# A two-layer decoder trunk on one core: gathered rows looked up one step earlier, zero products moved, transposes of probabilities to another bank

**Profile.** One profiled execution on the slowest core, in us unless ns is written; L12 is line 12 of the kernel. 1 busy time (PEld: TensorE's weight loads), 2 busy tenths in 40 slices (PEclk: granted clock), 3 DMA queues, 4 the chain that ended last, 5 costly groups with the idle time before them and its releaser, 6 DMA issues.

```text
span 1540.4 us, 21339 instructions
## 1 busy us (share of the span) xinstructions
PE 1512.7 (98%) x7528; PEld 1246.1 (81%) x7528; DVE 1231.1 (80%) x1366; ACT 1082.8 (70%) x1327; POOL 63.4 (4%) x78
## 2 busy tenths in 40 slices
PE   9999999999999999999999999999999999999997
PEld 6878788887888877888888888888888888888886
DVE  5556655546457669999999999999999999999997
ACT  5655644445354568778878888888888888888886
POOL 5000000000000000000000000000000000000130
PEclk9999999999999999999999999999999999999999
DMA  9901645686430439999999999999999999999980
GB/s 344 319 0 55 219 164 180 203 300 222 164 110 1 174 128 355 393 389 382 378 379 361 389 381 375 382 379 374 383 374 369 388 377 363 389 369 380 391 344 28
DMA packets 203418, 448.96 MB, mean 291 GB/s; under 512 B 6346, under 2 KB 37156, under 8 KB 203300
## 3 DMA queue, kind: packets, MB, share of 16 engines
q1 hardware_dynamic: 199648, 431.93, 76.8%
q0 software_dynamic: 3280, 15.73, 2.6%
q10 hardware_dynamic: 436, 0.57, 0.1%
HBM read 442.45 MB, written 9.96 MB: 294 GB/s over the span
## 4 chain that ended last, share of the span: by engine, by line
PE 91%; DVE 3%; DMA 3%; ACT 2%; issue 1%; POOL 0%; POOLq 0%; ACTq 0%; DVEq 0%
PE ps L1392 18%; PE ps L1387 18%; PE ps L1389 18%; PE ps L753 8%; PE ps L756 8%; PE ps L761 8%; DMA h<-token_rows,row_of 3%; PE ps L928 2%; PE ps L1415 1%; PE ps L890 1%; PE ps L862 1%; PE ps L1175 1%; PE ps L723 1%; PE ps L936 1%; PE ps L1369 0%
## 5 line engine op out<-in xcount | busy, mean ns | idle before, releaser
L2592 DVE TENSOR_TENSOR w_lo<-ring,w_hi 128x1024 fp32r<-128x1024 f32 x672 | 810.5, 1224 | 57.2 <-ACT w_hi L1896 18.1
L1896 ACT ACTIVATE w_hi<-ring 128x1024 fp32r<-128x1024 f32 x672 | 711.7, 1061 | 176.3 <-PE ps L1392 176.3
L1387 PE MATMUL ps<-w_hi,x_hi 128*128 128x512 f32 x896 | 354.0, 395 | 0.0
L1389 PE MATMUL ps<-w_hi,x_lo 128*128 128x512 f32 x896 | 349.0, 390 | 0.0
L1392 PE MATMUL ps<-w_lo,x_hi 128*128 128x512 f32 x896 | 276.6, 390 | 1.0 <-DVE w_lo L2592 0.9
L1997 DVE TENSOR_TENSOR f_w_lo<-ring,f_w_hi 128x1024 fp32r<-128x1024 f32 (+1 forms) x139 | 169.0, 1223 | 116.4 <-ACT f_w_hi L1520 116.0
L1520 ACT ACTIVATE f_w_hi<-ring 128x1024 fp32r<-128x1024 f32 (+1 forms) x139 | 145.2, 1053 | 117.7 <-PE ps L761 117.5
L1392 PEld LDWEIGHTS ps<-w_lo,x_hi 128*128 128x128 f32 x896 | 167.9, 188 | 37.7 <-DVE w_lo L2592 2.3
L1389 PEld LDWEIGHTS ps<-w_hi,x_lo 128*128 128x128 f32 x896 | 168.5, 188 | 33.2
L1387 PEld LDWEIGHTS ps<-w_hi,x_hi 128*128 128x128 f32 x896 | 168.3, 188 | 33.3
L753 PE MATMUL ps<-f_w_hi,hT_hi 128*128 128x512 f32 (+2 forms) x448 | 172.8, 388 | 1.4 <-DVE hT_lo L2007 1.4
(11 more groups left out here) (315 smaller groups left out, 1248.4 us busy)
## 6 DMA issues: line engine op xcount, KB each, us to landing
ring<-in_moe_w_gate SPq DMA_DIRECT2D x56, 2048.0 KB, 9.7
ring<-in_moe_w_up SPq DMA_DIRECT2D x56, 2048.0 KB, 10.3
ring<-in_moe_w_down SPq DMA_DIRECT2D x56, 2048.0 KB, 9.6
ring<-in_ffn_w_gate SPq DMA_DIRECT2D x11, 1024.0 KB, 5.5
ring<-in_ffn_w_up SPq DMA_DIRECT2D x11, 1024.0 KB, 8.0
ring<-in_ffn_w_down SPq DMA_DIRECT2D x11, 1024.0 KB, 5.2
ring<-in_w_in_ab SPq DMA_DIRECT2D x4, 2048.0 KB, 13.2
ring<-in_w_in_c SPq DMA_DIRECT2D x4, 2048.0 KB, 13.8
```

The source lines that it names most:

```text
L1387: pe.matmul(ps[:, bnk, :], hi, w_h, start=first_ and (bnk != part.open), stop=False, skip_group_check=True)
L1389: pe.matmul(ps[:, bnk, :], lo, w_h, start=False, stop=False, skip_group_check=True)
L1896: sc_.activation(w_hi[:, high_e.k % STAGES, :], raw(slot, q), ACT.Copy).then_inc(hi_ready, 1)
L2592: ve.tensor_tensor(w_lo[:, st, :], raw(slot, q), w_hi[:, st, :].bitcast(F32), ALU.subtract).then_inc(lo_ready, 1)
```

**Starting point.**

| | before |
|---|---|
| time, median of 3 | 1544.02 us (1541.2 to 1545.48) |
| profiled execution, its time | 1542.42 us |
| its span | 1540.4 us |
| TensorE busy | 1512.7 us, 98% |
| VectorE busy | 1231.1 us, 80% |
| ScalarE busy | 1082.8 us, 70% |
| mean granted TensorE clock | 0.998 of full speed |

**Computes.**

```python
u = h @ w_in
u_pool, q, k, v = jnp.split(u, [POOL_DIM, POOL_DIM + MOBA_DIM, POOL_DIM + 2 * MOBA_DIM], axis=-1)
y_a = pool_mixer(u_pool, pool_w, pool_scale)
y_b = moba_attention(q, k, v.reshape(shp))
x = x + jnp.concatenate([y_a, y_b], axis=-1) @ w_out            # layer 0
...
s = jnp.einsum('bshd,bmhd->bhsm', q, k) * (HEAD_DIM ** -0.5)    # cross-attention, both layers
p = jax.nn.softmax(s.astype(jnp.float32), axis=-1).astype(v.dtype)
o = jnp.einsum('bhsm,bmhd->bshd', p, v).reshape(B_, S_, XA_DIM)
...
for e in range(N_EXPERTS):                                      # layer 1
    out = out + gate[..., e:e + 1] * swiglu(h, wg[e], wu[e], wd[e])
```

**Modification.**

- Expert loop: `choose` and `find_rows` for the next expert, and the copy of the row numbers, stand one step earlier.
- First expert: the turn of the first step's activations (`e_turn`) stands behind the first weight part of the next step.
- First cross-attention: three zero products ahead of the turn of the first half of its result.
- Block attention: the ten zero products ahead of the first `weighted` are gone; the split of the pooled rows (`hT_hi[:, 0:2]`, `hT_lo[:, 0:2]`) stands behind the exponentials and copies of probabilities on ScalarE and VectorE.
- Last unit of both causal attentions: the last block of probabilities is turned into bank 0 in place of 4.
- Sparse attention: five of the products of `hidden(1, 0)` stand ahead of the wait for turned queries and keys.

```diff
             def turn(blocks, full, done, b, width=P, rows_=P):
-                bank_free(full, done)
+                if b in (4, 5):
+                    bank_free(full, done)
...
-                    if by_dve(is_causal, tt, kc):
+                    if last and tt == kc == 1:
+                        turn(blocks, act_turn_full, act_turn_done, 0)
+                    elif by_dve(is_causal, tt, kc):
                         dve_turn(blocks)
...
                 def turn_y(tt):
+                    if layer == tt == 0:
+                        keep_going(3, 3)
                     pe.wait_ge(heads_ready, t.next(heads_ready))
...
             turn_k(1)
-            keep_going(6, 10)
             pe.wait_ge(pooled_ready, 2)
             moba_weighted(0)
...
-            turn_probs(2, probs[0], True)
+            turn_probs(2, probs[0], True, last=True)
...
             nsa_turn_k(0)
+            hidden(1, 0, range(0, 5))
             pe.wait_ge(act_turn_done, t.value(act_turn_full))
             pe.wait_ge(dve_turn_done, t.value(dve_turn_full))
             nsa_scores(0)
...
-            hidden(1, 0)
+            hidden(1, 0, range(5, 16))
...
+            def first_turn():
+                pe.wait_ge(totals_taken, 1)
+                e_turn()
...
-                    e_wide(4, first_ and s == 0)
+                    e_wide(4, first_ and s == 0, first_turn if first_ and s == 1 else None)
...
-                    if s == 0 and first_:
-                        pe.wait_ge(totals_taken, 1)
-                    e_turn()
+                    if s or not first_:
+                        e_turn()
...
-                    if s == LAST - 1 and not last_:
+                    if s == LAST - 2 and not last_:
                         find_rows()
...
             exps(1, probs[1], True, lambda: turned_block(pT[:, 0, :]))
             turned_block(pT[:, 2, :])
-            k_stands(1)
+            exps(2, probs[0], True, lambda: k_stands(1))
+            turn_probs(pT, True)
             sc_.wait_ge(pooled_ready, 2)
             sc_.activation(hT_hi[:, 0:2, :], u[:, 0:2, 0:S], ACT.Copy).then_inc(yT_hi_ready, 1)
-            exps(2, probs[0], True)
-            turn_probs(pT, True)
...
             weighted_pools()
-            ve.wait_ge(yT_hi_ready, 1)
-            ve.tensor_tensor(hT_lo[:, 0:2, :], u[:, 0:2, 0:S], hT_hi[:, 0:2, :].bitcast(F32), ALU.subtract).then_inc(yT_lo_ready, 1)
             turn_probs(pT, True)
...
             turn_probs(pT, True)
+            ve.wait_ge(yT_hi_ready, 1)
+            ve.tensor_tensor(hT_lo[:, 0:2, :], u[:, 0:2, 0:S], hT_hi[:, 0:2, :].bitcast(F32), ALU.subtract).then_inc(yT_lo_ready, 1)
             y_low(slice(2, 4))
...
+                    if s == LAST - 2 and not last_:
+                        choose(it + 1)
                     if s == LAST - 1 and not last_:
-                        choose(it + 1)
-                    if s == LAST and not last_:
                         ve.wait_ge(row_of_full, t.next(row_of_full))
```

More of the change, by code:

```diff
@@ L898, in _, with turn_probs @@
             scores.k = 0
-            def turn_probs(a, buf, is_causal, between=None, only=None):
+            def turn_probs(a, buf, is_causal, between=None, only=None, last=False):
                 for tt, kc in blocks_of(is_causal)[slice(0, None) if only is None else only]:
@@ L1168, in _, with hidden @@
                 (dve_turn if m % 2 else act_turn)(pairs_of((m * 256, m * 256 + P)))
-            def hidden(v, hh):
-                if hh == 0:
+            def hidden(v, hh, js=range(16)):
+                if hh == js[0] == 0:
                     hidden.w = ring[:, unit(MID_FIRST + len(IN_C) + v), :].rearrange("p (k n) -> p k n", k=16)
-                for j in range(16):
+                for j in js:
                     mm = pe.matmul(ps[:, 6 + v, hh * 60:(hh + 1) * 60], hidden.w[:, j, hh * P:(hh + 1) * P],
@@ L1247, in nsa_probs_turn @@
             def nsa_probs_turn(a, only=None):
-                turn_probs(nsa + a, nsa_probs[a % 2], True, only=only)
+                turn_probs(nsa + a, nsa_probs[a % 2], True, only=only, last=a == 7)
             def nsa_y(m):
@@ L1395, in _, with e_wide @@
             part.k = 0
-            def e_wide(bnk, fresh=False):
+            def e_wide(bnk, fresh=False, behind_first=None):
                 for q in range(PARTS):
+                    if q == 1 and behind_first is not None:
+                        behind_first()
                     if fresh:
@@ L1501, in step, with turned_block @@
                 sc_.wait_ge(act_step, t.next(act_step))
-            def turned_block(dst, n=512, rows_=P, scale=1.0):
+            def turned_block(dst, n=512, rows_=P, scale=1.0, bank=4):
                 sc_.wait_ge(act_turn_full, t.next(act_turn_full))
-                sc_.activation(dst, ps[0:rows_, 4, 0:n], ACT.Copy, scale=scale).then_inc(act_turn_done, 1)
+                sc_.activation(dst, ps[0:rows_, bank, 0:n], ACT.Copy, scale=scale).then_inc(act_turn_done, 1)
             def arrived(slot, loads=1):
@@ L1583, in exps, with turn_probs @@
                     ins.then_inc(probs_ready, 1)
-            def turn_probs(to, is_causal):
+            def turn_probs(to, is_causal, last=False):
                 for k, (tt, kc) in enumerate(blocks_of(is_causal)):
@@ L1590, in turn_probs @@
                     elif not by_dve(is_causal, tt, kc):
-                        turned_block(to[:, slot_of(is_causal, k), :])
+                        turned_block(to[:, slot_of(is_causal, k), :], bank=0 if last and tt == kc == 1 else 4)
             def y_high(ks):
@@ L1717, in _ @@
             high(7, 0)
-            turn_probs(pT, True)
+            turn_probs(pT, True, last=True)
             y_high(slice(4, 6))
```

**Outcome.** The edit hardly moved the run time (-0.49%).

The changed kernel takes 1535.75 us, median of eight runs (1534.27 to 1538.61), beside 1544.34 us for the kernel before in as many runs (1541.2 to 1546.76). The ratio is 0.9951 with a 95% interval of 0.9940 to 0.9962, that is 0.49% or 7.6 us (5.9 to 9.3) faster; the two medians by themselves lie 8.6 us apart. The profiled execution has a span of 1532.4 us beside 1540.4 us, 8.0 us less. Of the eight executions of the changed kernel four took 1534.3 to 1534.5 us, the profiled one among them, and four took 1537.0 to 1538.6 us at a lower mean granted clock (0.995 to 0.997 in place of 0.998 or 0.999), so that the trace shows one of the quicker ones.

What follows compares the result with a forecast made beforehand. The prediction took TensorE to set the end, busy for 98% of the span. Its terms 2.5 (fetched rows) + 2.2 (block attention) + 1.3 (cross-attention) + 0.5 (sparse attention) = 6.5 us gave 1537.5 us, range 1532.5 to 1542.5.

Steps and rivals of the forecast that it cites:

- The gather's wait: Expert loop: a lookup one step earlier removes the whole wait of the fetched rows' turn in four experts, 2.5 us, perhaps 3.
- Ten zeros out of block attention: Block attention: without the ten zero products TensorE reaches the first product with values sooner, 2.2 us and a few tenths.
- The few tenths: Block attention: a few tenths of a microsecond more, from earlier exponentials and bank 0.
- The new order of the pooled rows: Block attention: the one copy on VectorE not yet made for the first product with values is freed; no size of its own.
- The danger that the forecast named: Block attention: the zeros held the clock; without them it stays at 0.62 for some 16 us, costing 6 us and more.
- The 1549 us given for that case: Whole kernel: time if the clock falls in block attention and the cross-attention's zeros fill no idle time, about 1549 us.
- Three zeros hold the clock in the first cross-attention: First cross-attention: three zeros fit into the 0.9 us wait before the result's turn and should hold the clock, 1.3 us.
- Five products of the compression moved into a wait of the sparse attention: Sparse attention: five products fill TensorE's 0.9 us wait for turned queries, a gain of 0.5 us.
- The first expert's moved turn: First expert: it removes a 0.9 us wait, but the products behind it then wait for the low weights: nothing gained.

**Why the prediction was right, and which of its terms were not.**

The forecast was 1537.5 us, 6.5 us less, with a range of 1532.5 to 1542.5 us; measured are 1535.75 us, within it, and faster by 0.49%. **The main cause is the lookup of the fetched rows, one step earlier in the expert loop.** Put alone into the kernel before, it gave 4.9 us (3.2 to 6.8) of the 7.6 us; taken back alone from the changed kernel, it left a gain of 3.9 us. With it the gather's rows are there before TensorE turns them, and the turns are a steady 118.9 us apart. The second cause is block attention without ten zero products, 2.5 us in the trace.

That the sum came so close is in part luck. Against the trace three of its terms were too small (the gather by 1.4 us, the products of the compression by 0.5 us, block attention by 0.3 us) and two too favourable (the cross-attention by 0.4 us, if its gain belongs to the change at all, and the first expert's moved turn by 0.45 us).

- *The gather's wait, forecast at 2.5 us, perhaps 3:* the mechanism was right, the size too small. The gather took 8.2 us (median of seven) from issue to landing, and the kernel before issued it about that long before its rows were turned. The forecast summed the idle times that the list of waits gives. The distances between the seven turns show what they cost: 118.9 us each with the earlier lookup, up to 120.3 us without. With the stretch up to the first turn that is 3.9 us in one execution, and 1.3 us in a second of the same kernel, where only 0.2 us were listed; what it costs in the mean only the 4.9 us (3.2 to 6.8) of the earlier lookup alone can tell. By the Trainium skill ("DMA: Bandwidth & Descriptors", "Anatomy of one DMA — SWDGE (gpsimd) path"), a transfer costs about 2.0 us and its bytes over 436 GB/s; for 128 rows of 4 KB that is an estimate of 3.2 us. The trace has 8.2 us, while the core's transfers together moved 374 to 398 GB/s in three stretches of the loop, and the measurement decides. The Trainium skill's rule to issue a transfer early and wait for it late (same page, "Rules for kernel authors") agrees with the trace: asked for 24 us ahead, the rows were waited for no longer.
- *Ten zeros out of block attention, forecast at 2.2 us and a few tenths:* right. The stretch fell from 15.56 to 13.08 us. With the zeros alone put back into the changed kernel it rose to 15.23 us at the same full clock. The few tenths came from the earlier exponentials alone (5.35 to 5.02 us from the first unit's product with values to the second's); bank 0 gave nothing, as the next turn then waited for VectorE's copy.
- *The new order of the pooled rows (their split behind the exponentials and copies of probabilities) frees a copy on VectorE:* right, and needed. With the old order alone put back into the changed kernel, still without the zeros, TensorE stood 1.78 us within the first product with values, and the clock then fell to 0.50; the stretch took 17.81 us, 2.25 us more than before the change. The danger that the forecast named, a clock that falls once the zeros are gone, came in that order, in one execution; in the new order the clock was 1.00. Its size was put too high: 16 us at 0.62 were forecast, and three stretches of four microseconds stood at 0.91, 0.50 and 0.74 before the clock was 1.00 again. The 1549 us given for that case do not follow from the forecast's terms: 6 us, and 0.7 us for three zeros that fill nothing, less 2.5 and 0.5 us, make about 1548 us.
- *Three zeros hold the clock in the first cross-attention, forecast at 1.3 us:* this step failed. The forecast took the loss as 1.5 us from the granted clock of 0.62, and the zeros as what prevents it. They fill the wait, and the stretch was 0.93 us shorter in the trace after. But without them two executions of other versions (the changed kernel without the three zeros, and the kernel before with the earlier lookup alone) also kept 1.00 and the same 6.4 us, while a second trace of the kernel before fell again to 0.72 and took 7.3 us. The fall comes in some executions without the zeros (two of four) and was in none of four with them, so a mean gain below 0.9 us is possible and not shown.
- *Five products of the compression moved into a wait of the sparse attention, forecast at 0.5 us:* too small. They are ten matmul instructions. Standing in the gap ahead of the first scores they lengthened it by 0.14 us (1.95 to 2.09 us from the turn's start), and the later stretch that lost them became 1.13 us shorter (3.66 to 2.53 us): 0.97 us in all with the rest. The wait list showed 0.9 us idle, after the modelled end of the work before. This is read from the two traces; no run changed it alone.
- *The first expert's moved turn, forecast at nothing:* it costs a little. Two waits of 0.9 and 0.7 us became one of 2.2 us for the low weights, and the turn now comes behind it. With the turn in its old place, and the lookup early in both, the stretch from the second step's first low-weight product to the last turn of rows was 808.40 us, with the moved turn 808.85 us, 0.45 us more. Those low weights come no earlier: they stand 3.73 us behind the last low-weight product of the first step before and 3.72 us after. Of five executions traced with the moved turn, two had the clock fall behind that wait (0.68 and 0.60 in one four-microsecond stretch), and the loop was 1.5 to 1.6 us longer still; in three traced with the old order it did not fall. Putting the turn back alone was not tried.

The terms of the trace add up: 2.5 + 0.9 + 1.0 + 3.4 (3.9 less the 0.45 of the moved turn) and 0.2 elsewhere are the 8.0 us between the spans.

**What to carry to other kernels.**

Read a recurring wait from the distances between the same instruction in successive loops, not only from the listed idle time: here 2.5 us of listed idle time cost 3.9 us, and in another execution 0.2 us cost 1.3 us. Where a transfer's latency in the loaded kernel is as long as its lead, move its request one step ahead; here that cost nothing that shows, as the engines that prepare it only changed their order and every turn stood 118.9 us behind the one before. Before zero products that stand in a stretch are taken out, find the wait that they cover and remove it first, or the wait comes back and may bring the clock down with it, as it did here in one execution (1.78 us idle, then a granted clock of 0.50).

**What the runs showed of the hardware.**

The same code at the same place kept the full granted clock in some executions and fell in others: in the first cross-attention without zeros it was 0.62 and 0.72 in two traces and 1.00 in two, a difference of 0.9 us each. The kernel before, unchanged, shows it by itself: from 8 to 12 us its clock was 1.00 in one execution and 0.59 in the other, and twelve products there took 2.85 us in the one and 4.43 us in the other. The idle time before them was 1.18 us and 1.59 us, but behind 1.59 us the changed kernel kept 1.00. An account of one trace against one other can therefore hold such a term that the change has no part in.
